# A macaron encoder block on eight cores: first column pairs in another order on every engine, last tile in quarters

**Profiler page.** The page is one execution under the profiler, slowest core; times in us unless marked ns, Lnnn a source line. Parts: engine busy times, 40 slices in busy tenths (PEclk is TensorE's granted clock), DMA queues, the critical chain, the costliest instruction groups (busy, mean ns, idle before and its releaser), DMA issues.

```text
span 948.0 us, 10783 instructions; the slowest of 8 cores (942.8 to 948.0 us)
## 1 busy us (share of the span) xinstructions
PE 914.8 (96%) x4089; PEld 746.3 (79%) x4089; DVE 654.4 (69%) x749; ACT 444.4 (47%) x538; POOL 321.9 (34%) x235
## 2 busy tenths in 40 slices
PE   6978899999999999999999999999999999999996
PEld 4866788888888888887778888888888878758885
DVE  5957756666656576666877676748965648459885
ACT  5662333333333333334546556535824435449574
POOL 0003435425434444264868777882000000000000
PEclk9999899999999999999999999999999999999999
DMA  8615323423243223437855626513714265999993
GB/s 258 211 46 166 101 89 101 135 75 123 69 143 101 89 100 125 154 101 217 268 192 177 201 68 211 142 36 133 268 68 133 71 207 178 315 321 314 322 305 97
DMA packets 74834, 152.35 MB, mean 161 GB/s; under 512 B 5408, under 2 KB 37280, under 8 KB 69920
## 3 DMA queue, kind: packets, MB, share of 16 engines
q1 hardware_dynamic: 62608, 139.29, 46.3%
q10 hardware_dynamic: 12176, 12.39, 4.3%
HBM read 130.95 MB, written 20.71 MB: 160 GB/s over the span
## 4 chain that ended last, share of the span: by engine, by line
PE 76%; DMA 5%; DVE 4%; POOL 3%; ACT 1%; issue 1%; ACTq 0%; DVEq 0%; SPq 0%
PE ps L853 49%; PE ps L1010 22%; PE ps L1019 2%; DMA low_plain<-w 2%; POOL lo L2622 2%; DMA st_b<-win 1%; PE ps L1036 1%; DVE lo_b L1947 1%; DMA b_spill<-diff 1%; DMA st_w<-wout 1%; PE ps L1085 1%; ACT hi L1479 1%; DMA b_lo<-wout 1%; POOL gb L2561 0%; DVE t_lo L2012 0%
## 5 line engine op out<-in xcount | busy, mean ns | idle before, releaser
L2055 DVE SCALAR_TENSOR_TENSOR x<-ps,x 128x512 f32<-128x512 f32 x140 | 94.6, 687 | 55.5 <-PE ps L853 54.2
L1010 PE MATMUL ps<-wt_part,a_hi 128*128 128x512 f32 (+1 forms) x392 | 117.5, 380 | 0.0
L2561 POOL TENSOR_TENSOR gb<-gb,rstd 128x512 f32<-128x512 f32 x20 | 44.2, 2209 | 132.3 <-DVE gb L1976 132.3
L1010 PEld LDWEIGHTS ps<-wt_part,a_hi 128*128 128x128 f32 x392 | 71.1, 188 | 13.8 <-issue 1.1
L1898 DVE TENSOR_TENSOR wt_part<-wt_raw,wt_part 128x2048 fp32r<-128x2048 f32 (+1 forms) x33 | 73.8, 2251 | 5.7 <-ACT wt_part L1384 5.6
L1010 PE MATMUL ps<-wt_part,a_lo 128*128 128x512 f32 (+1 forms) x200 | 75.4, 377 | 0.0
L853 PE MATMUL ps<-t_hi,hi 128*128 128x512 f32 x176 | 69.5, 395 | 3.7 <-DVE x L2055 3.1
L853 PE MATMUL ps<-t_hi,hi_b 128*128 128x512 f32 x160 | 63.5, 397 | 8.8 <-DVE gb L1976 6.1
L1384 ACT ACTIVATE wt_part<-wt_raw 128x2048 fp32r<-128x2048 f32 (+1 forms) x33 | 61.7, 1889 | 16.2 <-DMA wt_raw<-w 13.2
L853 PE MATMUL ps<-t_hi,lo 128*128 128x512 f32 x176 | 69.2, 393 | 0.0
L853 PE MATMUL ps<-t_lo,hi 128*128 128x512 f32 x176 | 69.0, 392 | 0.0
(11 more groups left out here) (367 smaller groups left out, 2238.3 us busy)
## 6 DMA issues: line engine op xcount, KB each, us to landing
wt_raw<-w SPq DMA_DIRECT2D x38, 1024.0 KB, 10.1
b_spill<-diff SPq DMA_DIRECT2D x41, 256.0 KB, 4.4
st_a<-win SPq DMA_DIRECT2D x20, 512.0 KB, 3.8
st_b<-win SPq DMA_DIRECT2D x20, 512.0 KB, 4.9
t_lo<-b_spill SPq DMA_DIRECT2D x20, 512.0 KB, 8.8
low_plain<-w SPq DMA_DIRECT2D x10, 1024.0 KB, 8.7
high_plain<-w SPq DMA_DIRECT2D x9, 1024.0 KB, 14.6
b_spill<-rawv SPq DMA_DIRECT2D x33, 256.0 KB, 4.9
```

The lines of the kernel that those rows point to most:

```text
L1010: mm = pe.matmul(to if units[b] < SOLID_UNITS else two(to), left[a], columns(units[b], start, n)[rows], start=first and part == 0, stop=la ...
L2055: dve.scalar_tensor_tensor(out=x[:, m, part], in0=ps[:, bank, :], scalar=0.5, in1=x[:, m, part], op0=ALU.mult, op1=ALU.add).then_inc(xacc, 1)
L2561: pool.tensor_tensor(gb[:, R], gb[:, R], rstd[:, R], ALU.mult).then_inc(g2_scaled, 1)
```

**Old kernel.**

| what | before |
|---|---|
| three timed runs | 950.72, 966.99, 1037.9 us |
| profiled execution: time, span of its slowest core | 950.18 us, 948.0 us |
| spans of the eight cores | 942.8 to 948.0 us |
| granted TensorE clock, mean of each core | 0.992 to 0.994 |
| PE busy | 914.8 us (96%) |
| DVE, ACT, POOL busy | 654.4, 444.4, 321.9 us |
| matmuls of product and of the later products in the chain that ended last (L853, L1010) | 49%, 22% |
| one matmul of 128x512 after another inside a product | about 0.23 us |
| first matmul, first matmul of J = 1, first matmul of the last product of J = 2 | 9.09, 44.50, 97.58 us |

**Reference program.**

```python
D_MODEL, SEQ, D_FF, EPS = 1024, 1024, 2752, 1e-6

def rmsnorm(x, g):
    y = x * lax.rsqrt(jnp.mean(x * x, axis=-1, keepdims=True) + EPS)
    return y * g

def swiglu(x, w_in, w_out):
    g, u = jnp.split(x @ w_in, 2, axis=-1)
    return (jax.nn.silu(g) * u) @ w_out

def reference(...):
    x = x + 0.5 * swiglu(rmsnorm(x, norm_ffn1), ffn1_w_in, ffn1_w_out)
    proj = rmsnorm(x, norm_mix) @ w_in
    ...   # retention branch and windowed attention branch, gated and merged
    x = x + merged @ w_out
    x = x + 0.5 * swiglu(rmsnorm(x, norm_ffn2), ffn2_w_in, ffn2_w_out)
    return rmsnorm(x, norm_final)
```

**Patch.**

1. The load of the small parameters moves from SyncE's queue to ScalarE's, and ScalarE executes one copy of a single column ahead of its first real work.
2. Rows 0 to 2 are loaded ahead of the first pair's weights; tiles 6 and 7 of the rows take buffers 0 and 3. ScalarE squares each tile as it lands, makes T3's high part and the root earlier.
3. TensorE spreads the norms after products 0 and 1 of J = 1 instead of after product 2.
4. VectorE makes T3's low part without waiting for the gate of the leading block, takes the reciprocal first, and executes the weight sums and all low parts of J = 2 ahead of the tail block and of the stored combinations. SyncE loads the second half of the weights for J = 3 ahead of the first stores instead of after them.
5. The low part of the very last weight tile is made in two halves, around the low part of the hidden values; its last 512 output columns are computed as two quarters of 256 columns (in two banks), the final sum of squares is partly added ahead of the last piece, and ScalarE stores the last 384 columns itself.

```diff
@@ sync
+                sp.wait_ge(lo1, 8)
+                load_wb(3)
                 store_first(0)
-                sp.wait_ge(lo1, 6)
-                load_wa(3)
                 store_rest(0)
...
-            sp.dma_start(par[:, :], params).then_inc(par_loaded, 16)
...
+            for t in range(3):
+                load_rows(t)
             load_wa(1)
             load_wb(1)
-            for t in range(3):
-                load_rows(t)
             sp.wait_ge(fw_lo_done, K4)
             load_rows(3)
             load_rows(4)
+            sp.wait_ge(sq_done, 1)
+            load_rows(6)
             sp.wait_ge(fw_lo_done, K4 + 1)
             load_rows(5)
-            for t in range(6, CH):
-                sp.wait_ge(sq_done, t - 5)
-                load_rows(t)
+            sp.wait_ge(sq_done, 4)
+            load_rows(7)
@@ tensor
                 product1(J1, 3, 0)
                 product1(J1, 3, 1)
-                product1(J1, 3, 2, 1, last=2)
                 pe.wait_ge(const_loaded, 32)
                 pe.wait_ge(first_copied, 1)
                 spread(1, FIRST_TAIL[0])
+                product1(J1, 3, 2, 1, last=2)
...
-            begin("last1")
-            down(FG, 0, 1).then_inc(group_done, 1)
+            pe.wait_ge(last_low, 1)
+            for q in range(2):
+                begin(f"last{q + 1}")
+                down(FG, 0, 1, q).then_inc(group_done, 1)
@@ scalar
+                for t in range(3):
+                    square_rows(t)
                 act.wait_ge(wa_loaded, 16)
                 high1(0)
+                square_rows(3)
                 t_high(T2, 12, slice(0, 3))
+                square_rows(4)
                 t_high(T2, 16, slice(3, K4))
                 t_high(T1, 16)
-                for t in range(4):
-                    square_rows(t)
+                act.wait_ge(first_done, 1)
+                act.wait_ge(sq_done, 3)
+                t_high(T3, 16)
                 act.wait_ge(comb1, 3)
                 high1(1)
...
-                act.wait_ge(tlo, 3)
-                copy_p1(J1, 3)
                 act.wait_ge(sq_done, CH)
                 act.wait_ge(const_loaded, 32)
                 root(ss[:, :])
+                act.wait_ge(tlo, 3)
+                copy_p1(J1, 3)
+                t_high(T4, 20)
                 act.wait_ge(comb1, 4)
                 high1(2)
-                t_high(T3, 16)
+                spread_out(1, FIRST_TAIL[0])
                 high1(3)
-                t_high(T4, 20)
+                next_weights(J1, 0)
                 copy_u2(J1, 3)
-                spread_out(1, FIRST_TAIL[0])
...
+            act.dma_start(par[:, :], params).then_inc(par_loaded, 16)
...
             act.wait_ge(par_loaded, 16)
+            act.activation(std[:, 0:1], par[:, 0:1], ACT.Copy)
             act.wait_ge(x_left, 16)
...
-            act.wait_ge(norm_total, 2)
-            act.activation(o_std[:, :], o_ss[:, 2:3], ACT.Sqrt, bias=eps_col, scale=1.0 / D).then_inc(std_done, 1)
+            act.wait_ge(norm_total, 3)
+            act.wait_ge(norm_squared, 5)
+            act.activation(o_std[:, :], o_ss[:, 2:3], ACT.Sqrt, bias=o_part[:, 1:2], scale=1.0 / D).then_inc(std_done, 1)
@@ vector
+                low1(J1, 1)
                 for k in range(K4):
                     t_raw(k, T4 + 1, 16)
-                low1(J1, 1)
-                dve.wait_ge(first_done, 2)
+                recip(1)
                 t_low(T3, 4)
-                recip(1)
                 low1(J1, 2)
+                low1(J1, 3)
                 t_low(T4, 5)
-                low1(J1, 3)
+                first_gate()
+                low1(J2, 0)
                 dve.wait_ge(tlo, 5)
                 c11(J1, 3)
-                weight_sums(J2)
-                low1(J2, 0)
-                first_gate()
-                c22(J1, 3)
-                low1(J2, 1)
                 dve.wait_ge(first_copied, 1)
                 dve.tensor_tensor(tail_in, tail_in, two(rstd[:, :]), ALU.mult).then_inc(evac, 1)
+                c22(J1, 3)
+                weight_sums(J2)
+                c12(J1, 3)
+                first_right()
+                first_left()
+                low1(J2, 1)
+                dve.wait_ge(b1_done, 1)
+                c21(J1, 3)
+                low1(J2, 2)
+                low1(J2, 3)
...   # then the tail, the combinations, and the reads of J = 2
-            lows(first + 4, first + 5)
+            last_low_half(0)
             low_hidden(FG)
+            last_low_half(1)
```

More of the change, by code:

```diff
@@ L95 @@
     GROUPS += [f"f_gate{_g}", f"turn_h{_g - 1}", f"f_up{_g}", f"f_out{_g - 1}"]
-GROUPS += [f"turn_h{FG - 1}", "f_rest", f"turn_h{FG}", "last0", f"f_out{FG - 1}", "last1"]
+GROUPS += [f"turn_h{FG - 1}", "f_rest", f"turn_h{FG}", "last0", f"f_out{FG - 1}", "last1", "last2"]
 HALVED = ["gate0", "gate1", "gate2", "q", "k7", "v7", "f_rest"]
@@ L132, in last_use @@
     elif name == f"f_out{FG}":
-        name = "last1"
+        name = "last2"
     return ended(f"{name}.{part}" if f"{name}.{part}" in GROUPS else name)
@@ L347, in block_program @@
         o_ss, o_std, o_inv = small("o_ss", [P, 3]), small("o_std", [P, 1]), small("o_inv", [P, 1])
+        o_part = small("o_part", [P, 2])
         sig_r, sig_a = (chunks(high_plain, c, 1) for c in (2, 3))
@@ L368, in block_program @@
         x3 = x2
+        LAST = ((slice(0, 4), 0, slice(0, HALF)), (slice(4, 6), 1, slice(0, HALF // 2)), (slice(6, 8), 2, slice(HALF // 2, HALF)))
         x_loaded = [sem(f"x_loaded{m}") for m in range(KT)]
@@ L423, in block_program @@
         sig_done, y_scaled, y_step = sem("sig_done"), sem("y_scaled"), sem("y_step")
-        y_squared, y_gated = sem("y_squared"), sem("y_gated")
+        y_squared, y_gated, last_low = sem("y_squared"), sem("y_gated"), sem("last_low")
         att_scaled, m_part, m_done = sem("att_scaled"), sem("m_part"), sem("m_done")
@@ L473, in like, with side_of @@
             return a.rearrange("p (k n) -> p k n", k=KT)
+        def side_of(a, i):
+            if len(a.shape) == 2:
+                return a.rearrange("p (k s n) -> p k s n", k=2, s=2)[:, :, i, :]
+            return a.rearrange("p (k s a) n -> p k s a n", k=2, s=2)[:, :, i, :, :]
         def columns(u, start, n):
@@ L477, in columns @@
                 return wt_part[u][:, start:start + n]
+            if n < HALF:
+                return wt_part[u][:, start // (2 * P), :]
             return wt_part[u][:, start // (2 * P):(start + n) // (2 * P), :]
@@ L503, in block_program @@
         BY_TOKEN, BY_GROUP, THIRD, FINAL = 2, 3, 4, 5
+        ROWS_AT = (0, 1, 2, 3, 4, 5, 0, 3)
         FIRST_TAIL, FIRST_UP, FIRST_GATE = (6, 7), (2, 5), (0, 1)
@@ L690, in ffn @@
                 load_wb(2)
-                store_first(0)
                 sp.wait_ge(lo1, 6)
                 load_wa(3)
+                sp.wait_ge(lo1, 8)
+                load_wb(3)
+                store_first(0)
                 store_rest(0)
-                for J in range(2, NP - 3):
+                pair_in(2, 1, False, second=False)
+                for J in range(3, NP - 3):
                     pair_in(J, J // 2, J % 2 == 1)
@@ L741, in load_rows @@
             def load_rows(t):
-                sp.dma_start(rows[t % 6][:, :], rows_in[t, :, :]).then_inc(rows_loaded[t % 6], 16)
-            sp.dma_start(par[:, :], params).then_inc(par_loaded, 16)
+                sp.dma_start(rows[ROWS_AT[t]][:, :], rows_in[t, :, :]).then_inc(rows_loaded[ROWS_AT[t]], 16)
             sp.dma_start(x[:, XO[0], L], xT[XO[0], :, L]).then_inc(x_left, 16)
@@ L807, in _ @@
                 load_tile(t)
-            for i in range(2):
-                sp.wait_ge(out_done[i], 1)
-                sp.dma_start(out[:, HALF * i:HALF * i + HALF], flat(gained[:, 4 * i:4 * i + 4, :])).then_inc(stored, 16)
+            sp.wait_ge(out_done[0], 1)
+            sp.dma_start(out[:, 0:5 * P], flat(gained[:, 0:5, :])).then_inc(stored, 16)
             sp.wait_ge(stored, 32)
@@ L1009, in three @@
                     rows = slice(0, left[a].shape[0])
-                    mm = pe.matmul(to if units[b] < SOLID_UNITS else two(to), left[a], columns(units[b], start, n)[rows],
+                    mm = pe.matmul(to if units[b] < SOLID_UNITS or n < HALF else two(to), left[a], columns(units[b], start, n)[rows],
                                    start=first and part == 0, stop=last and part == 2, **kw)
@@ L1313, in turn_hidden, with down @@
                 mm.then_inc(group_done, 1)
-            def down(g, j, i):
+            def down(g, j, i, quarter=None):
+                start, n = (0, HALF) if quarter is None else (HALF // 2 * quarter, HALF // 2)
                 t = TILE_AT[f"f_out{g}.{j}"]
@@ L1321, in down @@
                     left = (h_hi[rows, g % 2, k, :], h_lo[rows, g % 2, k, :])
-                    mm = three(ps[:, i, :], left, t, D * kk + HALF * i, HALF, g == 0 and k == 0, g == FG and kk == 1)
+                    opens = k == 0 and (g == 0 or quarter == 1)
```

(100 more changed lines are left out.)

**Predicted.** TensorE, busy 96% of the span, was taken as the bound. Waits 12.8 + clock 1.5 - new waits 1.8 = 12.5 us, plus start 0.8 and end 1.1, gave 950.7 - 14.4 = 936.3 us; predicted 936.5, range 931 to 949.

**Effect.** Change in run time: -1.5%.

The changed kernel took 936.91 us (median of 4 runs, 935.99 to 937.82). Beside the kernel before, which took about 951 us, the ratio is 0.9853 (95% interval 0.9829 to 0.9877), or 14 us less: a clear gain, but less than 2%. Some executions of every kernel are longer at a lower granted clock of one die or both, and the ratios here leave them out. The profiled execution took 937.37 us with a span of 935.6 us; the eight cores end between 929.8 and 935.6 us, against 942.8 to 948.0 us before.

What follows compares the result with a forecast made beforehand.

Steps and rivals of the forecast that it cites:

- The bound: From the last product of J = 2 at 97.58 us, matmuls run unbroken for 305 us; time saved earlier reaches the end.
- The sum: Whole kernel: 12.5 us from the first pairs, 0.8 at the start, 1.1 at the end; 14.4 us less, 936.3 us.
- why the J = 3 weights were late: Weight sums of J = 3 waited 5.4 us for weights queued behind the stores, delaying VectorE's read before product 6.
- the root in time: In J = 1, early root and reciprocal ready by about 48 us, before TensorE ends product 1 at 50 us.
- 1.8 us for new waits: In the first pairs, 1.8 us left for new small TensorE waits, subtracted from the gain.
- the read ahead of product 6: In J = 2, VectorE gets to this deciding read at about 82 to 84 us; unbroken TensorE wants it at 83.
- the clock: After the longest wait, granted clock 0.83: 39 matmuls in 10 us instead of 46, about 1.5 us lost and recoverable.
- the listed waits: TensorE's waits in the first pairs: 3.1, 2.3 and 6.1 us plus 1.3 of smaller ones, 12.8 us in all.
- The start: The 1.28 us table load moves ahead of x's landing; 0.8 us counted, as loads then pace the next steps.
- The end: Hidden low part 0.4 us earlier, shorter last pieces and sum off the way to the root some 0.7: 1.1 us.
- The other side: In-order queues jam, TensorE waits more in J = 2 and J = 3; 5 us more idle, 956 us; no own chance.

Runs made afterwards that it cites:

- the first four variants: Changed kernel with SyncE's or VectorE's J = 2 order put back (ratios 0.9921, 0.9869); kernel before with SyncE's new order or two ends alone (0.9982, 0.9994).

**Why the prediction was right, and which of its steps missed.**

The main cause of the gain is that most of TensorE's idle time in the first two column pairs went. From the first matmul of J = 1 to the copy of J = 3's product 0 the kernel took 61.4 us before and 49.8 us after (differences of the medians over the cores), 11.6 of the 12.65 us that the spans lost. About half of it is one wait, of 6.1 us: VectorE reads the bank that product 6 of J = 2 needs only behind the weight sums of J = 3, whose load came late because VectorE itself freed the load's buffer late. With the orders of SyncE and VectorE for J = 2 both put back, the kernel gave back 6.5 us, half of the 13.4 us that the whole change saved on that chip. The 6.9 us that were left are the new orders of J = 1 and the two ends together; the traces give the ends 1.85 us of it, and no run takes the parts of J = 1 apart.

- **The bound.** TensorE was said to be the limit from 97.58 us on, so that what is saved before reaches the end. Held: 12.2 us saved by J = 3 were 11.3 us at the last product stage, at about 624 us.
- **The sum.** Forecast was 936.5 us from 12.5 us in J = 1 and J = 2, 0.8 at the start and 1.1 at the end; measured 936.91 us. By the traces the terms are 11.6, 0.5 and 1.35 us, with 0.9 us given back between 100 and 635 us. The sum forecast was 14.4 us; the spans show 12.65 us and the timed runs 14 us. That the forecast came within half a microsecond is in part luck, as the terms below missed in both directions.
- **Missed: why the J = 3 weights were late.** The prediction had them queued behind the stores of the combinations. In the kernel before, the load was issued at 87.27 us, 0.02 us after VectorE's last low part of J = 2 had freed its buffer, and after the last store of a combination had been issued by 84.5 us. SyncE's new order alone, put into the kernel before, made no difference (ratio 0.9982, 0.9955 to 1.0009): the load went out first, and the stores it now held back made VectorE wait 5.4 us ahead of the same weight sums. The gain needs VectorE to pass the low parts at 74 us, ahead of the tail and the combinations, and SyncE to send the load ahead of the stores. With VectorE's new order and SyncE's old one the load was issued at 80.0 us behind seven stores, was there 9.4 us later, and TensorE waited 6.0 us; with SyncE's new order and VectorE's old one TensorE waited 7.1 us. The wait went although its cause was named wrongly, because both orders were in the change.
- **Missed: the root in time.** Root and reciprocal were to be ready by 48 us, before TensorE ends product 1 at 50 us. The reciprocal came at 49.87 us, TensorE had begun the last matmul of product 1 at 48.63 us, and it waited 1.2 us (3.1 before; on the other cores 0 to 3.0 us after the change). ScalarE squared the last three row tiles only from 43.6 to 46.7 us, then copied the banks of the first block, and then spent 1.28 us on a table load at 48.24 us ahead of the root.
- **Mis-sized: 1.8 us for new waits.** TensorE waits 4.9 us in J = 1 and J = 2 after the change: those 1.2, then 1.3 for the copy of product 0 of J = 2, which stands behind a silu that waits for VectorE's read of J = 1, and 2.4 for a copy whose buffer is freed by a product that VectorE makes behind the combinations, at 79.2 us. In the kernel before the first was 0.6 us and the second 0.4 us; there ScalarE copied product 0 of J = 2 ahead of that silu, which the list of the change leaves out. VectorE was ready for the read ahead of product 6 at 84.5 us, where 82 to 84 was forecast; it came at 85.33 us, as it had to wait 0.87 us for TensorE. TensorE did not wait for it, since its own two waits had made it late: its product 6 began at 87.89 us.
- **Mis-sized the other way: the clock.** 1.5 us was counted for the granted clock, from a row that began at 100 us; the low clock had begun at 97.6 us. From 97.58 to 103.58 us 14 matmuls started in 6.0 us in place of 3.2, 2.8 us lost at a granted clock of 0.51. After the change 8 matmuls behind the 2.4 us wait lost 1.6 us (0.53). The spreading matmuls, which came behind the 3.1 us wait, took 3.28 us until the next product before (granted clock 0.52) and 1.78 us after (1.00); these 1.5 us the sum left out. Together the clock gave back 2.7 us instead of 1.5, and the listed waits 12.8 - 4.9 = 7.9 us instead of 11.0, so that the two errors go against each other. That makes 10.6 of the 11.5 us between the two slowest cores. The rest is time that the list of waits does not count, as it starts from the modelled end of a matmul: from one start to the next, over the 0.23 us of a running product and with the spreading counted whole, the same stretch loses 20.4 us before and 9.0 us after, 11.4 us in all.
- **The start.** The 1.28 us table load left the path as said, and the first matmul came 1.8 us earlier (median of the cores). Only 0.5 us of it was left at J = 1, since TensorE then stood 2.3 us for the next x: the loads pace these steps, as forecast, and more strongly. The Trainium skill, "ScalarE: Activation LUTs", section "What ACT_TABLE_LOAD costs", measures about 1283 ns for such a load; the trace agrees with 1.28 us.
- **The end.** 1.35 us by the medians, against 1.1. In the trace the wait for the low part of the hidden values went (0.7 us before; TensorE now runs on from 923.90 us to the end without a listed wait), 256-column matmuls start 0.12 us apart, and from VectorE's last piece to the root it takes 1.05 us (930.26 to 931.31) where it took 1.67 us. A run with the two ends alone gave a ratio of 0.9994 (0.996 to 1.0028), too wide to confirm the term.
- **The other side.** It had in-order queues jam, so that J = 2 and J = 3 get worse by 5 us. That did not come, but each order alone shows how near it is: each turned one wait into another.

**What to carry to other kernels.**

For a late load look at what was issued last before it: when the wait for its buffer ends in the same moment as its issue, the queue's order is not what held it, and the engine that frees the buffer has to pass that work earlier. In an in-order queue a load put ahead of stores holds them back for as long as its own buffer is busy (VectorE then stood 5.4 to 5.9 us for a store here), so the two orders have to be changed together: alone each was worth about nothing. When one reckons how long a chain of engines takes, follow also the copies that stand behind another's wait in an in-order list; the next wait in TensorE's list decides, not only the longest one of before.

**What the runs showed of the hardware.**

The wait was not all that the idle time cost. Behind a wait of 6.1 us the matmuls of 512 columns started 0.43 us apart for about 5 us, and then 0.23 us apart again; behind the 1.2 us wait for the reciprocal the spreading ran at full clock at once. Busy time by stretch in the kernel before (the spreading behind a 3.1 us wait, product 6 of J = 1 behind 2.3 us, product 6 of J = 2 behind 6.1 us):

```profile
55.90:59.20 3.30, 3.29 (x17) 3.30 (x17) 3.30 (x3) 0.15 (x1) 0.00 (x0) 0.52 0.00 0
...
69.90:75.00 5.10, 5.04 (x22) 4.24 (x23) 4.05 (x3) 1.20 (x3) 4.93 (x3) 1.00 0.00 0
...
97.50:103.50 6.00, 5.92 (x14) 4.69 (x15) 5.01 (x5) 2.00 (x3) 3.68 (x2) 0.51 0.25 78
```

and after the change (the spreading behind 1.2 us, the product behind 2.4 us):

```profile
50.20:52.00 1.80, 1.78 (x17) 1.80 (x17) 1.80 (x1) 1.80 (x2) 0.00 (x0) 1.00 0.00 0
...
81.40:85.00 3.60, 3.60 (x11) 2.81 (x10) 2.99 (x4) 1.66 (x3) 0.45 (x1) 0.53 0.59 224
```

0.23 and 0.43 us for 512 columns, at granted clocks of 1.00 and 0.51, are the two levels of 2.4 and 1.2 GHz. The Trainium skill, "TensorE: Matmul & The Clock Gate", Part 1, says that activity releases the throttle and idleness brings it back. The rows behind 6.1, 3.1 and 2.4 us agree, but behind 2.3 us of idle time in the kernel before the clock stayed at 1.00. Behind the wait of 2.3 to 2.4 us that all eight cores have after the change, the matmuls of cores 0, 4, 5 and 7 then started 0.43 us apart for a while and those of cores 1, 2, 3 and 6 did not. So a wait of about this length costs 1.6 us of clock on one core and none on another.

On the chip of the first four variants most cores of the kernel before had a mean clock near 0.96. The traces of the variants show why: a long stretch at a granted clock near 0.81, from about 19 to 179 us in the core below, and in the 30 us shown of it TensorE was busy throughout. Busy time by stretch of the kernel with SyncE's order put back, core 2:

```profile
120.00:150.00 30.00, 30.00 (x116) 24.95 (x115) 17.49 (x20) 9.98 (x14) 10.77 (x8) 0.81 0.23 70
...
180.00:210.00 30.00, 30.00 (x134) 24.84 (x133) 18.36 (x22) 10.93 (x15) 14.04 (x9) 1.00 0.29 97
```

and core 0 of the same execution:

```profile
120.00:150.00 30.00, 30.00 (x134) 24.86 (x133) 19.04 (x24) 9.64 (x13) 11.09 (x8) 1.00 0.35 114
```

116 matmuls instead of 134 went through in 30 us. In this execution cores 2 and 3 had it (mean clock 0.964 and 0.965) and cores 0 and 1 of the same die did not (0.996 and 0.994). The place of the stretch differs: in the unaltered changed kernel on the second chip core 4 had it from about 84 to 244 us and core 0 only from about 670 to 825 us. The Trainium skill, "TensorE: Matmul & The Clock Gate", Part 1, tells of a peak-current limit that takes a whole die to 13/16 of the clock; the level agrees with the 0.81 here, the extent does not always, as in this execution it was two of the four cores of a die. On that chip a mean clock of 0.95 to 0.98, the mark of such a stretch, was in 218 of 248 core records of the kernel before, in 74 of 80 with SyncE's new order alone and in 74 of 88 with the two ends alone, but in 30 of 88 and 26 of 80 of the variants that had the new orders of J = 1 (the changed kernel with SyncE's or VectorE's order of J = 2 put back). So it went together with the old order of J = 1 there; why, was not tested and stays open. On the other chip it was rare in all kernels (4 of 64, 2 of 40 and 6 of 40).
